# Spreading the convolution epilogue of the up-projections between the weight splits, with the gate product on VectorE

### What does this kernel compute?

```python
def conv_ffn(h, w_up, conv_w, conv_b, w_down):
    up = h @ w_up                                   # 2048 -> 2 * 5632
    up_p = jnp.pad(up, ((0, 0), (CONV_WIDTH - 1, 0), (0, 0)))
    c = conv_b + sum(conv_w[j] * up_p[:, j:j + S] for j in range(CONV_WIDTH))   # 3 taps along tokens
    gate, val = jnp.split(c, 2, axis=-1)
    return (jax.nn.silu(gate) * val) @ w_down
```

### What does the change do?

In pairs with a unit the w_mod chunks are placed two in each block rather than all four from the end of the first block on. The steps behind a block are no longer done in two bunches (sum, then all taps) but one at a time between the halves h = 0 to 7 of the next two blocks. On ScalarE: copy of the low part after h = 3, last tap in two portions after h = 4 and 5, SiLU at h = 2 of the block after the next. On VectorE: sum ahead of h = 4, middle tap after h = 6, first tap after h = 0 of the block after that. The product of gate and value leaves GpSimd and stands on VectorE after h = 2 of a value block. The start of the down-projection takes the last block's steps in the same way.

```diff
-WITH_UNIT = "ggggmgmgmggm"          (now only for the other projections)
+UP_WITH_UNIT = "ggmgmg" * 2
...
 # ScalarE
+            def up(name, q, between=None):
...
+                        ended = (ph, 0, i0, i, r) if blk else (ph, 1, i0 - 1, i - 1, r)
+                        for half in range(2):
+                            h = 2 * (c % 4) + half
+                            if i0 > 0 or c >= 2:
+                                round_half(pair.m0 + c, half, r, raw_stride(pair))
+                            if i0 == 0 and blk == 0:
+                                continue
+                            if h == 2 and blk == 0:
+                                gate_silu(ph, i0 - 1, r)
+                            if h == 3:
+                                low_out(q, *ended)
+                            if h in (4, 5):
+                                last_tap(q, *ended, range(2 * (h - 4), 2 * (h - 4) + 2))
...
 # VectorE
+            def gated(q, ph, i0, i, r):
+                dve.wait_ge(sem("silu_done"), q * 11 + 1 + i0 + r)
+                dve.wait_ge(epi_done, ph.pairs[i0].b0 + 2 + 2 * r)
+                v.tensor_tensor(g[:, bass.ds(4 * i, 4), :], c_gate, c_val, ALU.mult).then_inc(sem("g_done"), 1)
...
+            def up(name, q, between=None):
...
+                        for half in range(2):
+                            h = 2 * (c % 4) + half
+                            if h == 4 and due:
+                                up_add(q, *ended)
+                            if i0 > 0 or c >= 2:
+                                low_half(at, half, r)
+                            if h == 0 and i0 > 0:
+                                tap(q, ph, blk, i0 - 1, i - 1, r, 0)
+                            if h == 2 and blk and i0 > 0:
+                                gated(q, ph, i0 - 1, i - 1, r)
+                            if h == 6 and due:
+                                tap(q, *ended, 1)
...
 # VectorE, start of the down-projection
-                evict_prev()
+                up_add(q, up_ph, 1, 10, 10, 0)
                 lead(name, range(3, 4))
-                epi_prev()
-                for j in range(2, 4):
-                    for half in range(2):
-                        low_half(ph.m0 + j, half)
+                tap(q, up_ph, 0, 10, 10, 0, 0)
+                for half in range(2):
+                    low_half(ph.m0 + 2, half)
+                tap(q, up_ph, 1, 10, 10, 0, 1)
+                for half in range(2):
+                    low_half(ph.m0 + 3, half)
+                tap(q, up_ph, 1, 10, 10, 0, 0)
+                gated(q, up_ph, 10, 10, 0)
...
 # GpSimd
-            def gated(name, q):
-                b0 = PH[name].pairs[0].b0
-                with pool.Fori(0, F // BLOCK) as i:
-                    pool.wait_ge(sem("silu_done"), q * 11 + 1 + i)
-                    pool.wait_ge(epi_done, b0 + 2 + 2 * i)
-                    gp.tensor_tensor(g[:, bass.ds(4 * i, 4), :], c_gate, c_val, ALU.mult).then_inc(sem("g_done"), 1)
-
-            gated("up1", 0)
...
-            gated("up2", 1)
```

More of the change, by code:

```diff
@@ L145, in plan @@
             blocks += 2
-            add(WITH_UNIT if mod else "g" * 8)
+            add((UP_WITH_UNIT if name.startswith("up") else WITH_UNIT) if mod else "g" * 8)
             if rest and i == 0:
@@ L511, in lead, with pairs @@
                     round_half(PH[name].m0 + h // 2, h % 2)
-            def pairs(name, epi, narrow=0, between=None, late=None, evict=None):
+            def pairs(name, epi, narrow=0, between=None):
                 ph = PH[name]
@@ L523, in body @@
                         if c == 1 and i0 > 0:
-                            (evict or epi)(ph, 1, i0 - 1, i - 1, r)
+                            epi(ph, 1, i0 - 1, i - 1, r)
                         if c == 5:
[L526 to L529, removed]
                             epi(ph, 0, i0, i, r)
@@ L532, in body @@
                             between(8 * i0 + c)
-                    if late:
-                        late(ph, i0, r)
                     if narrow and i0 == 0:
@@ L598, in epi_none @@
                 pass
[L600 to L626, removed]
+            def low_out(q, ph, blk, i0, i, r):
+                n = q * 22 + 2 * i0 + blk
+                act.wait_ge(w_used, block_end(ph, i0, blk) + 16 * r)
+                if n >= 2:
+                    act.wait_ge(sem("up_summed"), n - 1 + 2 * r)
+                nc.scalar.activation(up_low[blk], quad(blk).rearrange("p (f l s) -> p f l s", f=4, l=2)[:, :, 1, :],
+                                     ACT.Copy).then_inc(sem("up_low"), 1)
@@ new lines, in last_tap @@
+            def last_tap(q, ph, blk, i0, i, r, tiles):
+                layer = q + 1
+                dst = (c_gate, c_val)[blk]
+                n = q * 22 + 2 * i0 + blk
+                act.wait_ge(sem("up_summed"), n + 1 + 2 * r)
+                if i0 > 0:
+                    act.wait_ge(sem("g_done"), q * 11 + i0 + r)
+                last = 2 if layer == 1 else 6
+                for f in tiles:
+                    tap = col[:, last, bass.ds(4 * i + f + FT * blk, 1)]
+                    bias = col[:, 3, bass.ds(4 * i + f + FT * blk, 1)] if layer == 1 else 0.0
+                    nc.scalar.activation(dst[:, f, :], up_sum[blk][:, f, :], ACT.Identity, bias=bias,
+                                         scale=tap).then_inc(sem("conv_first"), 1)
@@ L630, in gate_silu, with body, down @@
                 nc.scalar.activation(c_gate, c_gate, ACT.Silu).then_inc(sem("silu_done"), 1)
-            def down(name, q, evict_prev, epi_prev):
+            def up(name, q, between=None):
                 ph = PH[name]
+                def body(i0, i, r, layout):
+                    pair = ph.pairs[i0]
+                    for c in range(8):
+                        blk = c // 4
+                        ended = (ph, 0, i0, i, r) if blk else (ph, 1, i0 - 1, i - 1, r)
[11 more added lines that the diff above has]
+                                last_tap(q, *ended, range(2 * (h - 4), 2 * (h - 4) + 2))
+                        if between:
+                            between(8 * i0 + c)
+                run_pairs(act, name, body)
+            def down(name, q, up_name):
+                ph, ended = PH[name], (PH[up_name], 1, 10, 10, 0)
                 def split_g(j, kt):
@@ L644, in down @@
                 lead(name, range(3))
-                evict_prev()
+                low_out(q, *ended)
                 lead(name, range(3, 4))
-                epi_prev()
-                for j in range(2, 4):
-                    for half in range(2):
-                        round_half(ph.m0 + j, half)
+                gate_silu(PH[up_name], 10, 0)
+                for half in range(2):
+                    round_half(ph.m0 + 2, half)
+                last_tap(q, *ended, range(4))
+                for half in range(2):
+                    round_half(ph.m0 + 3, half)
                 act.wait_ge(sem("g_done"), 11 * (q + 1))
@@ L798, in _ @@
             norm(1, "up1", {1: 2, 3: 3})
-            pairs("up1", epi_conv(1, 0), late=gate_silu, evict=evict_conv(0))
-            down("down1", 0, lambda: last_epi("up1", evict_conv(0)), lambda: last_epi("up1", epi_conv(1, 0)))
+            up("up1", 0)
+            down("down1", 0, "up1")
             lead("in2", range(2))
@@ L910, in last_row @@
                     gate_row(1)
-            pairs("up2", epi_conv(2, 1), between=last_row, late=gate_silu, evict=evict_conv(1))
-            down("down2", 1, lambda: last_epi("up2", evict_conv(1)), lambda: last_epi("up2", epi_conv(2, 1)))
+            up("up2", 1, last_row)
+            down("down2", 1, "up2")
             load_table(3)
@@ L970, in mod_chunk, with pairs @@
                                     ALU.add).then_inc(sem("modc_ready"), 1)
-            def pairs(name, epi, narrow=0, between=None, evict=None):
+            def pairs(name, epi, narrow=0, between=None):
                 ph = PH[name]
@@ L1072, in epi_residual @@
                 v.tensor_tensor(xs, main(blk).rearrange("p (t n) -> p t n", t=TT), xs, ALU.add).then_inc(epi_done, 1)
[L1074 to L1103, removed]
@@ L1105, in down, with up_add, tap @@
-            def down(name, q, evict_prev, epi_prev):
-                ph = PH[name]
+            def up_add(q, ph, blk, i0, i, r):
+                dve.wait_ge(sem("up_low"), q * 22 + 2 * i0 + blk + 1 + 2 * r)
+                v.tensor_tensor(up_sum[blk], quad(blk).rearrange("p (f l s) -> p f l s", f=4, l=2)[:, :, 0, :], up_low[blk],
+                                ALU.add).then_inc(sem("up_summed"), 1)
+            def tap(q, ph, blk, i0, i, r, j):
+                row = ((4, 5), (7, 8))[q][j]
+                shift = 2 - j
+                dst = (c_gate, c_val)[blk]
+                n = q * 22 + 2 * i0 + blk
+                dve.wait_ge(sem("conv_first" if j else "conv_second"), 4 * n + 4 + 8 * r)
+                for f in range(4):
+                    ins = v.scalar_tensor_tensor(
```

(34 more changed lines are left out.)

### Where does the old version spend its time?

One profiled execution on the slowest core, in us unless ns is written; L12 is line 12 of the kernel. 1 busy time (PEld: TensorE's weight loads), 2 busy tenths in 40 slices (PEclk: granted clock), 3 DMA queues, 4 the chain that ended last, 5 costly groups with the idle time before them and its releaser, 6 DMA issues.

```text
span 2338.4 us, 32827 instructions
## 1 busy us (share of the span) xinstructions
PE 2253.6 (96%) x12468; PEld 1950.0 (83%) x12468; DVE 1630.7 (70%) x1846; ACT 1133.2 (48%) x1363; POOL 166.7 (7%) x71
## 2 busy tenths in 40 slices
PE   7999998999999999999999999979999999999998
PEld 7889887887887888888798999868888888888886
DVE  5579677778778767767765676778786666675555
ACT  5454544445444555444445454545445554554444
POOL 0005100000011001000000110000010001010000
PEclk9999999999999999999999999999999999999999
DMA  8657376777767655877575454666676555555553
GB/s 296 222 171 245 126 286 220 268 252 260 259 233 260 239 188 199 314 278 280 204 251 180 158 167 144 241 227 230 242 256 242 181 195 185 178 186 206 196 188 118
DMA packets 190431, 512.85 MB, mean 219 GB/s; under 512 B 12201, under 2 KB 14201, under 8 KB 166409
## 3 DMA queue, kind: packets, MB, share of 16 engines
q1 hardware_dynamic: 190169, 511.51, 62.3%
q10 hardware_dynamic: 176, 0.14, 0.0%
HBM read 509.52 MB, written 2.10 MB: 219 GB/s over the span
## 4 chain that ended last, share of the span: by engine, by line
PE 74%; DVE 13%; issue 7%; ACT 5%; DVEq 1%; DMA 1%; ACTq 0%; POOL 0%; SPq 0%
PE ps L1624 16%; PE ps L1583 16%; PE ps L1584 16%; PE ps L1585 16%; PE ps L1626 8%; DVE w_lo L944 4%; ACT w_hi L497 3%; DVE region L1096 3%; DVE raw L964 2%; DVE region L1079 1%; ACT region L624 1%; PE ps L1722 1%; PE ps L1889 1%; DVE region L1049 0%; DVEq L1096 0%
## 5 line engine op out<-in xcount | busy, mean ns | idle before, releaser
L944 DVE TENSOR_TENSOR w_lo<-raw,w_hi 128x1024 fp32r<-128x1024 f32 x768 | 982.7, 1300 | 637.4 <-ACT w_hi L497 635.9
L497 ACT ACTIVATE w_hi<-raw 128x1024 fp32r<-128x1024 f32 x768 | 798.1, 1056 | 833.3 <-PE ps L1585 534.7
L1624 PE MATMUL ps<-a_hl,w_hi 128*128 128x512 f32 x2816 | 993.3, 398 | 34.4 <-DVE w_lo L944 34.3
L1626 PE MATMUL ps<-a_hl,w_lo 128*128 128x256 f32 x2816 | 787.6, 280 | 0.0
L1624 PEld LDWEIGHTS ps<-a_hl,w_hi 128*128 128x128 f32 x2816 | 531.3, 189 | 167.8 <-DVE w_lo L944 38.2
L1626 PEld LDWEIGHTS ps<-a_hl,w_lo 128*128 128x128 f32 x2816 | 533.0, 189 | 0.2 <-issue 0.2
L1583 PE MATMUL ps<-w_hi,a_hl 128*128 128x512 f32 x1280 | 501.5, 392 | 3.8 <-DVE a_hl L1062 2.2
L1585 PE MATMUL ps<-w_hi,a_hl 128*128 128x512 f32 x1280 | 498.2, 389 | 0.0
L1584 PE MATMUL ps<-w_lo,a_hl 128*128 128x512 f32 x1280 | 498.2, 389 | 0.0
L1583 PEld LDWEIGHTS ps<-w_hi,a_hl 128*128 128x128 f32 x1280 | 240.2, 188 | 57.9 <-issue 7.2
L1585 PEld LDWEIGHTS ps<-w_hi,a_hl 128*128 128x128 f32 x1280 | 240.3, 188 | 50.5
(11 more groups left out here) (187 smaller groups left out, 871.8 us busy)
## 6 DMA issues: line engine op xcount, KB each, us to landing
raw<-in_w_up SPq DMA_DIRECT2D x176, 1024.0 KB, 5.1
raw<-in_w_mod SPq DMA_DIRECT2D x96, 1024.0 KB, 4.9
raw<-in_w_in SPq DMA_DIRECT2D x88, 1024.0 KB, 5.1
raw<-in_w_down SPq DMA_DIRECT2D x88, 1024.0 KB, 4.8
raw<-in_w_out SPq DMA_DIRECT2D x32, 1024.0 KB, 5.1
x<-in_x SPq DMA_DIRECT2D x2, 1024.0 KB, 6.6
out_x<-x SPq DMA_DIRECT2D x4, 512.0 KB, 2.7
c_row<-in_c SPq DMA_DIRECT2D x1, 1024.0 KB, 9.7
```

What stands on the lines that cost most here:

```text
L497: nc.scalar.activation(w_hi[:, hh % HL_SLOTS, :], raw[:, n % RAW_SLOTS, half * HALF:(half + 1) * HALF], ACT.Copy).then_inc(hi_ready, 1)
L944: v.tensor_tensor(w_lo[:, hh % HL_SLOTS, :], raw[:, n % RAW_SLOTS, half * HALF:(half + 1) * HALF], w_hi[:, hh % HL_SLOTS, :].bitcast(F32), ...
L1624: mmul(bank, w_hi[:, hh % HL_SLOTS, wc], a_hl[:, kt, :, :].rearrange("p l s -> p (l s)"), start=first and kk == 0, stop=False, skip_group_ ...
L1626: mm = mmul(bank[:, S:2 * S], w_lo[:, hh % HL_SLOTS, wc], a_hi[:, kt, :], start=False, stop=last and kk == len(kts) - 1, skip_group_check= ...
```

### What were the times without the change?

| | |
|---|---|
| time, median of 3 (us) | 2334.57 (2334.16 to 2337.19) |
| profiled execution: time / span (us) | 2340.2 / 2338.4 |
| PE busy | 2253.6 us, 96% |
| VectorE (DVE) busy | 1630.7 us, 70% |
| ScalarE (ACT) busy | 1133.2 us, 48% |
| GpSimd (POOL) busy | 166.7 us, 7% |
| chain that ended last, by engine | PE 74%, DVE 13%, issue 7%, ACT 5% |
| HBM traffic over the span | 219 GB/s |

### What was predicted before the run?

The order of VectorE's work was taken to hold up TensorE in unit pairs. Recovering 7 x 4.3 + 3 x 3.4 = 40 us, plus a few elsewhere in up1, less some kept back, gave 2293 us, range 2281 to 2308.

### What happened to the run time?

Change in run time: -1.2%.

The changed kernel takes 2306.91 us (median of 4 runs, 2300.81 to 2311.62) against 2334.36 us for the kernel before: a ratio of 0.9879, 95% interval 0.9848 to 0.9910, so 27.5 us or 1.2% faster. Its profiled execution took 2302.4 us, span 2300.6 us.

A forecast was written before the change was run, and what follows sets the result against it.

The forecast's parts named there:

- The limit is the order of VectorE's work, not its amount: In pairs with a unit, the order of VectorE's work limits TensorE, though VectorE is busy for only 40 of 50 us.
- The second block is overloaded, 24.8 us against 22, and four slots of halves cannot carry the slack over: In a unit pair the second block costs VectorE 24.8 us against TensorE's 22, the first only about 15.5.
- The GpSimd product slows splits; moving it gains: Beside GpSimd's product two splits take 4.55 us, not 2.60; on VectorE it adds 1.3 us a pair, removes about 2.
- 40 us at full recovery: Gain in the later unit pairs of up1 and up2: 7 x 4.3 + 3 x 3.4 = 40 us.
- The first unit pair of each phase is left out: The first unit pair of each phase has no earlier block behind it, so the sum leaves it out.
- Pairs without a unit do not change: Pairs without a unit, where VectorE is busy for 32 of 50 us, do not change.
- TensorE at 44.0 us a pair: In up pairs without a unit TensorE never stops, so the 256 matmuls of a pair take 44.0 us.
- VectorE's 95% load may keep some back: VectorE's 95% load, with the transfer rate, may keep back some of the 40 us gain.

### Why was the prediction right, and where its sum was off?

The forecast was 2293 us, 41 us less than before, in a range of 2281 to 2308; measured were 2306.91 us and 27.5 us less. That is a narrow hit, 1.1 us inside the range, and two of the four runs (2311.4 and 2311.6 us) lay outside it. The direction and the seat of the gain were right, the cause given was partly wrong, and two losses were missing from the sum.

**The main cause.** Before, TensorE stopped twice in every pair of blocks that carries a w_mod unit, 23.0 us in 14 stops over seven pairs of up1, because the next split came late from VectorE, though VectorE was busy for only 40 of 50 us. The seven stops at the end of a pair (13.9 us) came from VectorE's idle time while ScalarE rounded late: they went when ScalarE's tap alone was moved. The seven in mid-pair (9.1 us) came from the split that GpSimd's product stretched from 1.2 to 3.4 us; this is worked out from the traces, and no run shows it by itself. After, in the same pairs, it does not stop at all, and they take 44.4 us instead of 49.3 (up1) and 47.7 (up2). Either part of the change does this by itself: with only the w_mod chunks placed two in each block the kernel took 2308.7 us, and with only the steps spread and the product moved it took 2302.6 us, both without a stop in these pairs and both level with the whole change within the noise. The gains do not add, since both remove the same stops.

**"The limit is the order of VectorE's work, not its amount": right.** With the chunk order alone VectorE was busy for 38.2 us a pair, before 38.5, and TensorE ran through. With the whole change it was 37.5 us.

**"The second block is overloaded, 24.8 us against 22, and four slots of halves cannot carry the slack over": wrong.** With the old order of chunks in the changed kernel the second block had the same four chunks and TensorE never stopped, though VectorE was busy for 23.8 us on it against TensorE's 22.6. The halves that lie ready do carry an excess of this size. The 24.8 us agree with the trace of before (24.8 us busy) by luck. The forecast added mean durations, while instructions that follow each other directly overlap in the trace (eight taps take 3.47 us, not 8 x 0.48). The trace has in it the 2.2 us by which the product stretched two splits. With the product moved alone the same steps took 22.7 us, at most 0.7 us over 22.

What the ready halves could not carry as well was idle time of VectorE in that block: ScalarE waited for VectorE's sum, took its tap and only then rounded the next halves, and VectorE sat idle for 3.3 us. Moving only ScalarE's tap behind the roundings in the kernel before removed all seven stops at the end of a pair, and of 23.0 us 7.4 were left, all in mid-pair. It took the pairs from 49.3 to 46.4 us and the kernel to 0.9908 (0.9884 to 0.9932). The forecast added up busy times and left out this wait of one engine on the other.

**"The GpSimd product slows splits; moving it gains": right, but the gain is small.** Two splits that take 2.35 us together took 4.55 beside the product. The first of them, 3.42 instead of 1.2 us, is what TensorE waits for in mid-pair: without the stretch it would have been ready before TensorE was, in all seven pairs. But with the product alone moved to VectorE all 14 stops stayed, 19.7 us in sum, and the kernel took 0.9979 (0.9963 to 0.9995) of before, since the product then stood on VectorE ahead of the same split. With it moved back in the changed kernel nothing was lost (0.9857 against 0.9879, overlapping intervals). The Trainium skill, "SBUF — State Buffer", section "Who interferes with whom", says that a VectorE instruction with two SBUF inputs contends with a GpSimd instruction that reads SBUF, and calls the contention an exclusive lock. The trace agrees: the product ended at 554.66 us, and the stretched split, with its two inputs, at 555.74, 1.1 us later, where a split by itself takes 1.2.

**"40 us at full recovery": the term was about right.** The traces give 34.7 + 9.9 = 44.6 us. Of the 34.7 us, 23.0 are the stops and about 5 the lower clock behind three of them.

**"The first unit pair of each phase is left out": the missing loss.** Both became slower, 50.0 to 53.3 us and 50.6 to 53.3 us. The new order puts a w_mod chunk (2.28 us on VectorE) ahead of splits for which TensorE is already waiting; that wait rose from 2.3 to 4.1 us in up1, and behind it TensorE ran for 3.4 us at 1.2 GHz, which before it did not (some 1.5 us more). With the old order in the first pairs alone they took 49.6 and 49.9 us. The forecast looked at the steady state only.

**"Pairs without a unit do not change", "TensorE at 44.0 us a pair": the second missing loss.** TensorE has two paces with no stop in either, 44.4 and 45.2 us a pair. In the profiled run the last six pairs of up2 fell on the slower one, which cost 5.1 us. Over some 20 steady pairs of the two phases that would be up to about 17 us (an estimate, 20 times 0.86), more than the spread between runs (2300.8 to 2311.6 us). That the other runs differ for this reason is possible and was not shown, since only one run of each kernel has a trace.

**"VectorE's 95% load may keep some back": it did not.** VectorE was busy for 37.5 of 44.4 us in these pairs, 84%; the 95% came from the same sum of mean durations.

### What carries over to other kernels?

Before adding up an engine's busy time against its partner's, look for its idle time inside the loaded stretch and ask what it waits for: two in-order engines that hand work back and forth (sum, tap, rounding) can idle for each other even when both have room, and one step moved behind the work that the other needs next may be half the cure. Take the work of a loaded stretch from a timeline and not from mean durations, which count overlaps twice and mix in stretched instructions. When several remedies remove the same stop, test each alone, since their gains do not add. And when side work is spread evenly for the steady state, keep it out of the start of a phase, where nothing lies ready yet.

### What did the runs show of the hardware?

Where nothing stopped it, TensorE's pace took one of two values and kept it for hundreds of microseconds. A half of the up-projection (16 matmuls) took 2.77 or 2.83 us (start to start), at granted clock 1.00 and PE busy throughout. Two rows of the run with the product back on GpSimd show both, the slower with the matmuls of up1 and the faster late in up2:

```profile
650.00:700.00 50.00, 50.00 (x285) 43.33 (x285) 41.98 (x52) 28.59 (x32) 3.20 (x1) 1.00 0.78 282
1850.00:1900.00 50.00, 50.00 (x290) 44.12 (x290) 32.56 (x39) 25.16 (x30) 6.55 (x2) 1.00 0.56 189
```

VectorE's load does not choose it: it was fast in up1 of the changed kernel at 42 of 50 us and slow late in up2 at 32. It was only ever seen to change where a half ran long: at a wait, in a few cases at a delay of about 0.1 us that the trace shows as no wait, or at the few matmuls of another kind in the fifth pair of up2. In the five kernels without stops in up1 it held from the second pair of up1 to the last. Behind the interruption in up2 it was fast in the kernel before and in three of the others, slow in the changed kernel and in three. What picks the pace at a restart stays open.

Behind three of the seven end stops of before (1.4 to 2.6 us long) the granted clock was at its lower level, 1.2 GHz, for 3.4 us; the mean clock of such a 50 us stretch is 0.97, and where one half took all of it, that half was 4.45 us long instead of 2.8. Two other stops of the same 2.1 us were not followed by it. The changed kernel shows none of that in its later unit pairs.

A VectorE split beside a GpSimd product took 3.42 instead of 1.2 us when the product had 2.3 us left to run, and 2.10 us in the changed kernel with the product back on GpSimd, when it had 1.0 us left. The split gave way until the product was done.
